# Projection of a two-branch streaming layer: 448 rows and two slots of 64, one 512-column matmul for heads 1 to 7

## The diff under test

x is laid out as 448 prompt rows and two slots of 64 columns, T = 576. On cores 0 to 3 the first slot holds the 32 sample rows (and 32 rows of zeros) and the second the last 64 prompt rows; on cores 4 to 7 it is the other way round. Heads 1 to 7 multiply the first 512 columns, so that cores 0 to 3 have all prompt rows but the last 64, which their own rows don't need, and the sample, and cores 4 to 7 have the prompt alone. Head 0 of each core, whose keys, values and state are handed out, still multiplies all 576, in two halves of 288. The sample's rows now belong to cores 0 to 3, eight rows each. Two flags in the small inputs, S_A and S_B, say which slot is which; with them the gates are brought into the order of time ahead of the scans, and back behind them. The larger x takes the room of one of the five 1 MB buffers of the ring raw_a, and the order of the first loads of the next stage is changed with it.

```diff
-T = SEQ + DEC
+SLOT = SEQ // CORES
+LEAD = SEQ - SLOT
+T = SEQ + SLOT
 HB = T // 2
+SAMPLE_CORES = CORES // 2
-QP, QS = SEQ // CORES, DEC // CORES
+QP, QS = SEQ // CORES, DEC // SAMPLE_CORES
-RING_A, RING_M, RING_X = 5, 1, 6
+RING_A, RING_M, RING_X = 4, 1, 6
-LATE = A_QUARTERS - 28
+LATE = A_QUARTERS - 20
-BETWEEN_QUARTERS = {LATE + 2: 0, LATE + 5: 1, LATE + 8: 2, LATE + 10: 3, LATE + 12: 4}
+BETWEEN_QUARTERS = {LATE + 2: 0, LATE + 5: 1, LATE + 8: 2, LATE + 10: 3}
-SLOT_OF = [Z_SLOT, M_SLOT, 2, 3, 4, 1, 0] + [X_SLOT + i for i in range(RING_X)]
+SLOT_OF = [Z_SLOT, M_SLOT, 2, 3, 1, 0] + [X_SLOT + i for i in range(RING_X)]
...
                     for n_, (w, x) in enumerate(((w_hi, x_hi), (w_hi, x_lo), (w_lo, x_hi))):
-                        for half in range(2):
-                            last = nc.tensor.matmul(out[:, half, :], w[:, s % 4, i * P:(i + 1) * P],
-                                                    x[:, k, half * HB:(half + 1) * HB],
-                                                    start=k == 0 and n_ == 0, stop=k == KT - 1 and n_ == 2)
+                        stationary, start, stop = w[:, s % 4, i * P:(i + 1) * P], k == 0 and n_ == 0, k == KT - 1 and n_ == 2
+                        if STREAM[t][0]:
+                            last = nc.tensor.matmul(one_bank(u), stationary, x[:, k, 0:SEQ], start=start, stop=stop)
+                        else:
+                            for half in range(2):
+                                last = nc.tensor.matmul(out[:, half, :], stationary, x[:, k, half * HB:(half + 1) * HB],
+                                                        start=start, stop=stop)
...
+            def exchange(a):
+
+                n_ = a.shape[0]
+                in_place, over = sm[0:n_, S_A:S_A + 1], sm[0:n_, S_B:S_B + 1]
+                for i, s in enumerate((slice(LEAD, SEQ), slice(SEQ, T))):
+                    ins = nc.vector.tensor_scalar(swap[0:n_, i, :], a[:, s], over, None, ALU.mult)
+                link(ins)
+                for i, s in enumerate((slice(LEAD, SEQ), slice(SEQ, T))):
+                    ins = nc.vector.scalar_tensor_tensor(out=a[:, s], in0=a[:, s], scalar=in_place, in1=swap[0:n_, 1 - i, :],
+                                                         op0=ALU.mult, op1=ALU.add)
+                link(ins)
...
             def gate_scans():
...
+                exchange(gl[:])
+                exchange(gz[0:HEADS, :])
...
+            def gates_in_place():
+
+                dve.wait_ge(g4_written, 1)
+                exchange(g4[:])
```

More of the change, by code:

```diff
@@ L42 @@
 N_OWN_IN = IN_S + QS
[L44 removed]
+UW = T + 3 * PAD
 CW = UW - PAD
 PAST_MIX_LO = 3 * T + UW + CW + T + T + W + (2 * 3 + 2 * HEADS) * W + 8 - 2 * D_MODEL
[L47 removed]
+CS = LEAD + PAD
+CT = CS + SLOT + PAD
 TILE = KT * P
@@ L168 @@
 S_M0 = S_BG + 1
-S_SC = S_M0 + 1
+S_M0_OWN = S_M0 + 1
+S_A, S_B = S_M0_OWN + 1, S_M0_OWN + 2
+S_SC_B = S_B + 1
+S_SC = S_SC_B + PAD
 S_SH = S_SC + HEADS * PAD
@@ L301, in build @@
         neg_max, psums, inv, sel = sb("neg_max", [P, 1]), sb("psums", [P, 1]), sb("inv", [P, 1]), sb("sel", [P, W])
-        with nc.sbuf_tensor("s_prob", [64, PAST + DEC], f32) as s_prob:
+        with nc.sbuf_tensor("s_prob", [P, PAST + DEC], f32) as s_prob:
             pass
-        kw_tok, st_sb = sb("kw_tok", [P, NCH + 1, DK]), sb("st_sb", [P, 2, DK + 1])
-        past_prob = sb("past_prob", [64, 160])
+        kw_tok, st_sb = sb("kw_tok", [P, NCH + 2, DK]), sb("st_sb", [P, 2, DK + 1])
+        past_prob = sb("past_prob", [P, 160])
         c0 = sb("c0", [P, 2, DK + 1])
         blk_f = c0[:, 0, 0:P]
-        s_max, s_sum, s_inv = sb("s_max", [64, 1]), sb("s_sum", [64, 1]), sb("s_inv", [64, 1])
-        s_sel = own_first[0:64, (HEADS - 1) % PLACES, 0, 0:DEC]
-        att_s, att_sq, att_r = (dabs[:, i * HEADS * QS:(i + 1) * HEADS * QS] for i in range(3))
+        s_max, s_sum, s_inv = sb("s_max", [P, 1]), sb("s_sum", [P, 1]), sb("s_inv", [P, 1])
+        s_sel = own_first[:, (HEADS - 1) % PLACES, 0, 0:HEADS * QS]
+        att_s, att_sq, att_r = (ah[:].rearrange("p a t -> p (a t)")[:, i * HEADS * QS:(i + 1) * HEADS * QS] for i in range(3))
+        swap = sb("swap", [P, 2, SLOT])
         gate_raw = rows[:].rearrange("p a r t -> p (a r t)")[0:GATE_W, 0:T]
@@ L346, in build, with columns, parts @@
         HIGH_AT = [KT + up_tile(f + 1) + 1 if f < BLOCKS - 1 else KT + down_tile(f - 1) + 1 for f in range(BLOCKS)]
+        def columns(h):
+            return SEQ if h else T
+        def parts(h):
+            pairs = [(slice(0, LEAD), slice(0, LEAD)), (slice(CS, CS + SLOT), slice(LEAD, SEQ))]
+            return pairs if h else pairs + [(slice(CT, CT + SLOT), slice(SEQ, T))]
         def wide_of(h, n):
@@ L658, in pick_own @@
                 pe.wait_ge(pick_loaded, 16)
[L659 to L662, removed]
+                for c in range(NCH):
+                    last = nc.tensor.matmul(psum[0:G_ROWS - G_M, 7, 0:W], gcol[:, c, G_M:G_ROWS], pick[:, c, :],
+                                            start=c == 0, stop=c == NCH - 1)
                 last.then_inc(pick_done, 1)
@@ L674, in mean_squares @@
                     for i, part in enumerate((sq_hi, sq_lo)):
-                        last = nc.tensor.matmul(psum[:, 5 + half, 0:320], blk[:], part[:, half * 320:(half + 1) * 320],
+                        last = nc.tensor.matmul(psum[:, 5 + half, 0:(T + W) // 2], blk[:],
+                                                part[:, half * (T + W) // 2:(half + 1) * (T + W) // 2],
                                                 start=i == 0, stop=i == 1)
@@ L697, in scores @@
                 for c in range(NCH):
-                    nc.tensor.matmul(psum[:, 6, c * W:(c + 1) * W], mk_T[:, c * P:(c + 1) * P], mq_T[:], start=True, stop=True)
-                nc.tensor.matmul(psum[0:DEC, 6, NCH * W:(NCH + 1) * W], mk_T[:, CS:CW], mq_T[:], start=True, stop=True
-                                 ).then_inc(scores_done, 1)
+                    last = nc.tensor.matmul(psum[:, 6, c * W:(c + 1) * W], silu_e[:, c * P:(c + 1) * P], mq_T[:],
+                                            start=True, stop=True)
+                last.then_inc(scores_done, 1)
             def weights_to_keys(p):
@@ L736, in own_state @@
                     nc.tensor.matmul(psum[:, 7, 0:DK + 1], kw_tok[:, c, :], mv_tok[:, c, :], start=c == 0, stop=c == NCH - 1)
-                nc.tensor.matmul(psum[:, 7, DK + 1:2 * (DK + 1)], kw_tok[0:DEC, NCH, :], mv_tok[0:DEC, NCH, :],
+                nc.tensor.matmul(psum[:, 7, DK + 1:2 * (DK + 1)], kw_tok[:, NCH + 1, :], mv_tok[:, NCH - 1, :],
+                                 start=True, stop=True)
+                nc.tensor.matmul(psum[:, 7, 2 * (DK + 1):3 * (DK + 1)], kw_tok[0:SLOT, NCH, :], mv_tok[0:SLOT, NCH, :],
                                  start=True, stop=True).then_inc(state_done, 1)
@@ L796, in sample_scores @@
                         pe.wait_ge(qk_ready, HEADS)
-                    last = nc.tensor.matmul(psum[0:64, 4, 0:SAMPLE_KEYS], q_all[:, h, :],
+                    last = nc.tensor.matmul(psum[:, 4, 0:SAMPLE_KEYS], q_all[:, h, :],
                                             tile[:, h * SAMPLE_KEYS:(h + 1) * SAMPLE_KEYS],
@@ L804, in sample_new_scores @@
                 for h in range(HEADS):
-                    last = nc.tensor.matmul(psum[0:64, 4, SAMPLE_KEYS:SAMPLE_KEYS + DEC], q_all[:, h, :], k_new[:, h, :],
+                    last = nc.tensor.matmul(psum[:, 4, SAMPLE_KEYS:SAMPLE_KEYS + DEC], q_all[:, h, :], k_new[:, h, :],
                                             start=h == 0, stop=h == HEADS - 1, skip_group_check=True)
@@ L812, in sample_to_keys @@
                 for c in range(PAST // P + 1):
-                    w = P if c < PAST // P else DEC
-                    last = nc.tensor.matmul(psum[0:w, 4, c * DEC:(c + 1) * DEC], s_prob[:, c * P:c * P + w], s_sel,
-                                            start=True, stop=True)
+                    n_, rows_ = (P, HEADS * QS) if c < PAST // P else (DEC, HEADS * QS)
+                    out = psum[:, 4, c * rows_:(c + 1) * rows_] if c < PAST // P else psum[0:DEC, 5, 0:rows_]
+                    last = nc.tensor.matmul(out, s_prob[:, c * P:c * P + n_], s_sel, start=True, stop=True)
                 last.then_inc(sT_done, 1)
@@ L834, in sample_to_features @@
                 for h in range(HEADS):
-                    last = nc.tensor.transpose(psum[:, 4, h * DEC:(h + 1) * DEC], att_rows[:, h * DK:(h + 1) * DK],
-                                               ident[0:DEC, 0:DEC])
+                    rows_ = HEADS * QS
+                    last = nc.tensor.transpose(psum[:, 4, h * rows_:(h + 1) * rows_], att_rows[:, h * DK:(h + 1) * DK],
+                                               ident[0:rows_, 0:rows_])
                 last.then_inc(att_turned, 1)
@@ L1068, in squares @@
                     act.wait_ge(work_ready, 1)
-                nc.scalar.activation(sq[:, 0:T], k_T[:], ACT.Square)
```

(80 more changed lines are left out.)

170 lines of the change are left out of this document (92 added, 78 removed).

## The program it belongs to

```python
xn = rms_norm(x, norm1_w)                                  # 512 prompt rows, 32 sample rows, 2048 features
aq, ak, av, mq, mk, mv, mo, mi, mf = split_in(xn @ w_in)   # 7 projections of 8 heads x 128, and 16 gates
q, k = head_norm(aq), head_norm(ak)
att = two_map_attention(q, [cache_k, k], [cache_v, av])    # prompt without cache; sample has 1024 cached keys
qc, kc = silu(causal_conv([mq, mk], conv_w))               # 3 rows of history: zeros or state_conv
h, C1, n1, m1 = mlstm(qc, kc, mv, mi, mf)                  # causal; the sample starts from state_C, state_n, state_m
x = x + concat(norm(att), norm(h) * sigmoid(mo)) @ w_out
x = x + square(relu(rms_norm(x, norm2_w) @ w_up)) @ w_down # hidden width 8192
```

## The kernel as it stood

| what | before |
|---|---|
| median time | 1016.91 us |
| profiled execution, its time | 1014.78 us |
| its span (slowest core, of 1007.1 to 1013.0 us) | 1013.0 us |
| TensorE matmul, busy share | 984.6 us, 97% |
| TensorE weight load, busy share | 809.0 us, 80% |
| VectorE, busy share | 700.4 us, 69% |
| ScalarE, busy share | 576.9 us, 57% |
| moved by DMA | 229.17 MB, mean 226 GB/s |
| projection matmuls of 272 columns (L610) | 1984 + 992 records |

### One profiled run, no edit

One profiled execution on the slowest core, in us unless ns is written; L12 is line 12 of the kernel. 1 busy time (PEld: TensorE's weight loads), 2 busy tenths in 40 slices (PEclk: granted clock), 3 DMA queues, 4 the chain that ended last, 5 costly groups with the idle time before them and its releaser, 6 DMA issues. The chain is left out here.

```text
span 1013.0 us, 15011 instructions; the slowest of 8 cores (1007.1 to 1013.0 us)
## 1 busy us (share of the span) xinstructions
PE 984.6 (97%) x5968; PEld 809.0 (80%) x5968; DVE 700.4 (69%) x1075; ACT 576.9 (57%) x888; POOL 21.1 (2%) x55
## 2 busy tenths in 40 slices
PE   6999999999999999999999999999999999999997
PEld 5977899999989999999997756666767777766664
DVE  6885754556656554554637639898898888878875
ACT  7655554435545334343426427877777777766664
POOL 1010100000000000000000000000000000000000
PEclk9999999999999999999999999999999999999999
DMA  9977742645545324044219899999999999999994
GB/s 273 278 217 210 205 117 71 160 136 137 153 135 144 92 66 145 10 126 130 87 43 291 283 322 323 346 346 323 347 344 340 327 345 345 325 346 345 339 333 145
DMA packets 58486, 229.17 MB, mean 226 GB/s; under 512 B 6960, under 2 KB 7600, under 8 KB 38992
## 3 DMA queue, kind: packets, MB, share of 16 engines
q1 hardware_dynamic: 56880, 224.26, 68.6%
q0 software_dynamic: 1248, 3.74, 2.2%
q10 hardware_dynamic: 288, 0.22, 0.1%
HBM read 226.88 MB, written 1.30 MB: 225 GB/s over the span
## 5 line engine op out<-in xcount | busy, mean ns | idle before, releaser
L610 PE MATMUL psum<-x_parts,w_hi 128*128 128x272 f32 x1984 | 333.9, 290 | 0.0
L610 PEld LDWEIGHTS psum<-x_parts,w_hi 128*128 128x128 f32 x1984 | 281.0, 188 | 2.3
L1329 DVE TENSOR_TENSOR w_lo<-raw_a,w_hi 128x512 fp32r<-128x512 f32 (+1 forms) x228 | 153.2, 684 | 180.6 <-ACT w_hi L981 180.2
L981 ACT ACTIVATE w_hi<-raw_a 128x512 fp32r<-128x512 f32 (+1 forms) x228 | 139.7, 623 | 212.4 <-PE psum L610 200.6
L610 PE MATMUL psum<-x_parts,w_lo 128*128 128x272 f32 x992 | 205.0, 288 | 0.0
L610 PEld LDWEIGHTS psum<-x_parts,w_lo 128*128 128x128 f32 x992 | 155.5, 188 | 0.0
L842 PE MATMUL psum<-b_first,mix_hi 128*96 128x512 f32 x212 | 66.1, 393 | 0.0
L1662 DVE TENSOR_TENSOR w_lo<-raw_x,w_hi 128x1024 fp32r<-128x1024 f32 x44 | 52.5, 1223 | 8.2 <-ACT w_hi L1237 7.5
L842 PE MATMUL psum<-b_first,hid_hi 128*96 128x512 f32 x172 | 53.9, 394 | 1.0 <-DVE b_first L1745 1.0
L1662 DVE TENSOR_TENSOR w_lo<-raw_a,w_hi 128x1024 fp32r<-128x1024 f32 x40 | 47.6, 1222 | 10.3 <-ACT w_hi L1237 9.6
L1662 DVE TENSOR_TENSOR b_first<-raw_x,b_first 128x1024 fp32r<-128x1024 f32 x42 | 51.3, 1221 | 1.0
(11 more groups left out here) (350 smaller groups left out, 1734.7 us busy)
## 6 DMA issues: line engine op xcount, KB each, us to landing
raw_x<-in_mlp SPq DMA_DIRECT2D x57, 1024.0 KB, 24.5
raw_a<-in_proj SPq DMA_DIRECT2D x224, 256.0 KB, 4.7
raw_a<-in_mlp SPq DMA_DIRECT2D x50, 1024.0 KB, 25.8
raw_a<-in_core SPq DMA_DIRECT2D x10, 1024.0 KB, 8.7
raw_x<-in_core SPq DMA_DIRECT2D x10, 1024.0 KB, 11.2
raw_m<-in_mlp SPq DMA_DIRECT2D x10, 1024.0 KB, 23.7
raw_g<-in_mlp SPq DMA_DIRECT2D x10, 1024.0 KB, 25.5
x_stage<-in_x SPq DMA_DIRECT2D x7, 544.0 KB, 10.3
```

Source lines behind the costliest of these rows:

```text
L610: last = nc.tensor.matmul(out[:, half, :], w[:, s % 4, i * P:(i + 1) * P], x[:, k, half * HB:(half + 1) * HB], start=k == 0 and n_ == 0, s ...
L981: nc.scalar.activation(w_hi[:, s % 4, 0:n_], raw_quarter(s)[:, 0:n_], ACT.Copy).then_inc(hi_ready, 1)
L1329: nc.vector.tensor_tensor(w_lo[:, s % 4, 0:n_], raw_quarter(s)[:, 0:n_], w_hi[:, s % 4, 0:n_].bitcast(f32), ALU.subtract).then_inc(lo_read ...
```

## A guess before measuring

The prediction took TensorE to bound the stage of heads 1 to 7. Its terms summed as 1017 - 33 + 9 = 993 us; it forecast 994 us, between 984 and 1007.

## On the chip

The edit saved 2.3% of the run time.

The kernel after the change takes 993.7 us (median of four executions) against 1017.1 us before: the ratio is 0.9774, with a 95% interval of 0.9760 to 0.9787, 2.3% or 23 us faster. Executions in which the cores of one die ran at a lower granted clock and took longer (here one of 1065 us) are left out of every ratio.

A forecast was written before the change was run, and what follows sets the result against it.

The forecast's parts named there:

- small operations: Heads 1 to 7: the small float32 operations for the 32 sample rows leave these heads, about 2 us less.
- costs elsewhere: Head 0, the start, the gates and the last stage: several small costs, 9 us more in all.
- The mechanism: Heads 1 to 7: TensorE bounds the stage, so time taken off its matmuls comes off the end.
- main term: Heads 1 to 7: 1344 pairs of 272-column matmuls become single 512-column ones, 253 to about 230 ns each, 31 us less.
- the exchange of the gates: Head 0, quarters for the own rows at VectorE's pace: the exchange gives VectorE some 2 us more.
- The prediction's fear: Heads 1 to 7: with 128 stationary columns a single matmul takes the pair's 253 ns; 1025 us, chance of slower 0.05.
- 288 columns: Head 0 and the gates: 480 matmuls move 288 columns instead of 272, each perhaps 7 ns longer, 3 us more.
- the larger x: At the start: x is 6% longer to load and to split, 1 us more.
- the lost buffer: Last stage: one 1 MB tile less loaded ahead, 3.1 us a tile, counted as 2 us since TensorE is busy too.
- the sample's attention: The sample's attention: wider stationary tiles, 1 us more.

## Afterwards

### Why the prediction was right in its sum, and which of its terms were off

What was predicted: 994 us from 1017, by 31 us won on the matmuls of heads 1 to 7 and 2 us on small operations, less 9 us of costs elsewhere. Measured: 993.7 us, a ratio of 0.9774. The mechanism and its main term were right. That the sum was met to a microsecond is partly luck: the small operations gave 3 us more than predicted, waits that were not in the sum took 5 us, and the exchange of the gates cost 2 us more, the rest of head 0 less.

**The main cause is the cheaper product in heads 1 to 7, and it has two halves.** Between 400 and 460 us both traces show TensorE without a pause while VectorE is busy half of the time. A product took 253.8 ns in two matmuls of 272 columns and takes 230.8 ns in one of 512 (means over 380 and 396 groups of three products that stand complete in the traces; 251 and 227 where nothing came between). 1344 x 23.0 ns = 31 us, as predicted. Put alone into the old kernel, with the sample's 32 columns left out in these heads, the single matmul made it 2.0% faster, of 2.3% for the whole change. With the new layout kept and the 512 columns cut into two matmuls of 256, the kernel took 1013.4 us beside 1023.0 before on the same chip, a ratio of 0.9886: about half of the net gain was gone. A pair of 256 took 242.2 ns in the mean there. So of the 23.0 ns of a product 11.6 came from multiplying 32 columns less, and 11.4 from issuing one matmul instead of two; that is 15.6 and 15.3 us of the 31. A pair of 256 took 240 ns where nothing came between, a single 512 took 227 to 230, and the columns are the same: a matmul costs some 10 to 13 ns here besides its columns, at the full clock. The Trainium skill, "TensorE: Matmul & The Clock Gate", section "Wait — 56ns, not 53.3ns?", has for the distance of two starts at the full clock the columns over 2.4 GHz plus about 2.5 ns. By that, as an estimate, 272 columns would take 115.8 ns and 512 take 215.8, and the pair would be only 16 ns dearer than the single. The traces have 125.6 and 227 to 230 ns for these float32r products with new weights each time; here the measurement decides.

**The prediction's fear, that 128 stationary columns slow the single matmul down, did not come true.** It was the way to "slower" (253 ns a product, 1025 us). The single ran at 227 to 230 ns, no slower than the 230 ns of the 512-column matmuls with 96 stationary columns. Two matmuls of 256 at 240 ns a pair also rule out a floor of 126 ns a matmul.

**The small operations gave more than the 2 us predicted, and new waits took it back.** In the kernel before, the starts around the two transposes, the product for the scores and the one for the values on the sample's 32 columns are 0.22, 0.28 and 0.22 us apart; seven heads make 5 us. Against that stand waits that the prediction had not named: in heads 1 to 7 TensorE stood still for 0.8 us before the change and 5.8 us after it. With shorter quarters, the steps for the head before come sooner after one another, and TensorE now waits for ScalarE's and VectorE's part of them, 1.4 + 0.8 + 0.7 us. 2.2 us more lie ahead of the same transposes; the profile names no releaser for them, but VectorE finished the tile that they read about 0.1 us before both starts. These waits grew as the product became faster: 0.8 us at 253.8 ns, 2.9 us at 242.2 (two matmuls of 256), 4.0 us at 234.6 (the single matmul alone in the old kernel), 5.8 us at 230.8. -31.0 - 5.0 + 5.0 = -31.0 us; the traces say -30.4 (429.8 to 399.4 us).

**Head 0 cost what was predicted in all, differently divided.** Predicted were 3 us for 288 columns, 1 us for the larger x and 2 us for the exchange of the gates between the two slots; the start of head 1 moved by 6.3 us on the slowest cores and by 6.9 us in the median of the cores. In a run without the exchanges it moved by 2.2 us (3.2 in the median), and the kernel took 995.4 us beside 1023.0 before on the same chip, 0.5% less than with them. So the term that was mis-sized most is the exchange: it costs about 4 us, twice the 2 us set down, although its operations take only 2.9 us of VectorE in the timeline. (Two traces of the kernel before, from two chips, differ by 1.2 us in the median start of head 1, so these shares hold to about a microsecond.) VectorE falls behind just where the quarters for the own rows need a low part every 0.7 us, and between 36 us and head 1 TensorE stood still for 5.1 us with the exchanges and 3.2 us without them (medians of the cores): 1.9 us of the 4. The rest is TensorE's clock. On the slowest core after the change TensorE first waited 2.3 us and then 1.7 us there, each time for VectorE, and its next matmuls of 512 columns started 427 ns apart, which is the pace of 1.2 GHz, until about 88.4 us; then 232 ns again. Before the change, on the slowest core, there was a wait of 0.7 us and one of 1.7 us at this place, and eight matmuls at 427 ns. In the window from 80 to 90 us the mean granted clock was 0.66 on six of the eight cores and 0.83 on two; without the exchanges it was 1.00 on four and 0.83 or 0.84 on four. By the Trainium skill, "TensorE: Matmul & The Clock Gate", section "What's actually happening", TensorE runs at half the clock when it has been idle and gets 2.4 GHz back once it has been busy. The traces agree with the two levels, 427 ns against 232 ns for the same matmul, and the slow stretches lie behind waits; but not every such wait brought one on, since on core 2 without the exchanges the clock stayed at 1.00 behind a wait of 1.7 us.

**The last stage gave back 2.5 us, of 2 us predicted for the lost buffer and 1 us for the sample's attention.** The stage up to the first transposes before the MLP is 0.7 us longer (89.2 to 89.9 us), the MLP 1.8 us (380.0 to 381.8). The sample's attention was not measured apart. With four buffers alone the old kernel was 0.32% slower (0.14 to 0.50), 3.3 us. The prediction counted 2 of the 3.1 us of a tile because TensorE is busy there too. The windows show how both are true: at first TensorE sets the pace while the tiles loaded ahead are used up, since the DMA engines bring only 334 to 344 GB/s; then it waits for them. That a tile less costs its full transfer from there on fits the 3.3 us, but the interval (1.4 to 5.1 us) holds the 2 us as well.

**What stays open.** The single matmul alone won 20.7 us where 31 had been expected of it. About 5 us of that are the pace of a product, 234.6 ns instead of 230.8; the place of x is the likely reason, as 128 bytes between two places of x made about the same difference after the change (403.8 us instead of 399.4 for heads 1 to 7). Three us are waits like those above (4.0 against 0.8 us). The last stage of that run was 3.3 us longer than that of the kernel before on the slowest core, and 5.8 us in the median of the cores (478.3 and 472.5 us); but the two traces come from different chips, and the cause stays open.

### What to carry to other kernels

Where a profile shows TensorE without pauses, read the distance of two starts, not the length of a matmul, for the two shapes in question: their difference times the number of products gave 31 us, and the stage of these matmuls became 30.4 us shorter, though two smaller terms of 5 us each, left out of this, cancelled. Faster matmuls also bring pauses of their own, as the other engines' results are wanted sooner: 0.8 us of them became 5.8. Count a fixed part for every matmul, so that one matmul at full width beats two, and padding that makes a second matmul necessary costs more than its columns. Work that is moved to another engine for it must be priced where it lands: 2.9 us of VectorE cost 4 us, because they came where TensorE was being fed just in time, and the longer waits also brought longer stretches at half the clock. And if a stage is fed by full DMA engines, a buffer less ahead of it can cost its transfer at the end, however busy the other engines look at the start: here 3.3 us (1.4 to 5.1) for a tile of 3.1 us.

### What was not expected of the hardware

The place of x in the state buffer changes the pace of TensorE: with x and the tiles placed behind it moved by 128 bytes, and the weights left where they were, heads 1 to 7 took 403.8 us instead of 399.4, three products of 512 columns 690 to 710 ns instead of mostly 680. In the kernel before, where a row of x is 2176 bytes and not 2304, the single matmul ran at 700 ns for three as well. Only this one step was tried, so no rule of addresses is shown.

TensorE and the DMA engines can take turns at being the bound of one stage. Between 700 and 800 us TensorE is busy all the time and the DMA engines have a share of 0.99 to 1.00; which of the two ends the stage depends on how many tiles were ahead at its start, and on the chip: the kernel before needed 469.2 us for the stage on one and 478.4 us on the other, with the same 430 us for heads 1 to 7. Between 850 and 950 us it was fed at 336 and 344 GB/s on the first, at 338 and 335 on the other. The Trainium skill, "DMA: Bandwidth & Descriptors", section "Specifications", gives about 358 GB/s of HBM bandwidth for a core; the windows of the last stage shown here have 334 to 344 GB/s with all eight cores loading.
